# Two sets of search state and four buffers for rectified index products in a sparse-attention encoder layer

## What was changed

The tiles `bis`, `wid` and `bst`, which hold the state of a search, exist twice, and tiles take them in turn. With this the statistics of tile i wait for the mask of tile i-2 in place of i-1, in the dependences of the scheduler and in the semaphore wait. The `rr` buffers are four in place of two, so rectification n waits for the sum of n-4 in place of n-2, again in both places. A scratch area for dynamic DMA is declared smaller.

```diff
+NRR = 4
...
-    nc = bass.Bass("TRN2", target_bir_lowering=False)
+    nc = bass.Bass("TRN2", target_bir_lowering=False, dynamic_dma_scratch_size=1024)
...
-    bst = sb("bst", [128, 9, 6], F32)
-    wid = sb("wid", [128, 2, NITER], F32)
+    bst_r = [sb("bst%d" % j, [128, 9, 6], F32) for j in range(2)]
+    wid_r = [sb("wid%d" % j, [128, 2, NITER], F32) for j in range(2)]
     two = sb("two", [128, 2, NITER], F32)
-    bis = sb("bis", [128, 12], F32)
+    bis_r = [sb("bis%d" % j, [128, 12], F32) for j in range(2)]
...
-    rr = [sb("rr%d" % j, [128, 512], F32) for j in range(2)]
+    rr = [sb("rr%d" % j, [128, 512], F32) for j in range(NRR)]
...
+    def search(i):
+
+        j = 1 if i == S else i % 2
+        return bis_r[j], wid_r[j], bst_r[j]
...
-                if rr_no[key] >= 2:
-                    out.append(("DVE", ("A",) + rr_at[rr_no[key] - 2]))
+                if rr_no[key] >= NRR:
+                    out.append(("DVE", ("A",) + rr_at[rr_no[key] - NRR]))
...
-            return [("DVE", ("A",) + last_idx[i])] + ([("DVE", ("mask", i - 1))] if i != S and i >= 3 else [])
+            return [("DVE", ("A",) + last_idx[i])] + ([("DVE", ("mask", i - 2))] if i != S and i >= 4 else [])
...
     def dve_bracket(ve, i):
+        bis, wid, bst = search(i)
...
         if i != S:
-            ve.wait_ge(*at("mb", S if i == 2 else i - 1))
+            ve.wait_ge(*at("mb", S if i <= 3 else i - 2))
...
-        if no >= 2:
-            ac.wait_ge(*at("sc_", rr_at[no - 2]))
-        e.activation(out=rr[no % 2][:, 0:n], in_=w_bank("dot", key)[:, 0:n], func=AF.Relu, scale=wabs[:, h:h + 1]).then_inc(sig("act_idx", "rr", key), 1)
+        if no >= NRR:
+            ac.wait_ge(*at("sc_", rr_at[no - NRR]))
+        e.activation(out=rr[no % NRR][:, 0:n], in_=w_bank("dot", key)[:, 0:n], func=AF.Relu, scale=wabs[:, h:h + 1]).then_inc(sig("act_idx", "rr", key), 1)
```

More of the change, by code:

```diff
@@ L1317, in dve_sum @@
                     ve.wait_ge(*at("mb", i - 2))
-            e.tensor_scalar(out=dst, in0=rr[no % 2][:, 0:n], scalar1=wsgn[:, 0:1], scalar2=None, op0=ALU.mult).then_inc(sig("dve_idx", "sc_", key), 1)
+            e.tensor_scalar(out=dst, in0=rr[no % NRR][:, 0:n], scalar1=wsgn[:, 0:1], scalar2=None, op0=ALU.mult).then_inc(sig("dve_idx", "sc_", key), 1)
         else:
             ve.wait_ge(*at("sc_", (i, c, h - 1)))
-            e.scalar_tensor_tensor(out=dst, in0=rr[no % 2][:, 0:n], scalar=wsgn[:, h:h + 1], in1=dst, op0=ALU.mult,
+            e.scalar_tensor_tensor(out=dst, in0=rr[no % NRR][:, 0:n], scalar=wsgn[:, h:h + 1], in1=dst, op0=ALU.mult,
                                    op1=ALU.add).then_inc(sig("dve_idx", "sc_", key), 1)
```

## What the kernel has to compute

```python
dots = jnp.einsum('bthd,bsd->bths', q_idx, k_idx).astype(jnp.float32) * (IDX_DIM ** -0.5)
score = jnp.einsum('bths,bth->bts', jax.nn.relu(dots), w_idx.astype(jnp.float32))
score = jnp.where(chunk_admissible(pos_q, pos_k)[None], score, -jnp.inf)
_, sel = lax.top_k(score, n_top)
k_sel = gather(k, sel)
v_sel = gather(v, sel)
...
logits = jnp.einsum('btkgd,btjkd->btkgj', qg, k_sel).astype(jnp.float32) * (B_HEAD_DIM ** -0.5) + bias
p = jax.nn.softmax(logits, axis=-1).astype(v.dtype)
o = jnp.einsum('btkgj,btjkd->btkgd', p, v_sel)
```

## Baseline

| | before |
|---|---|
| median of 3 runs | 1394.11 us |
| profiled execution, own time | 1392.77 us |
| its span, slowest core | 1391.2 us |
| spans of the 8 cores | 1386.1 to 1391.2 us |
| TensorE matmul busy | 997.0 us (72%) |
| ScalarE busy | 980.1 us (70%) |
| VectorE busy | 914.3 us (66%) |
| GpSimd busy | 314.4 us (23%) |
| mean granted TensorE clock | 0.882 to 0.886 of full speed |

### Its profile

The page is one execution under the profiler, slowest core; times in us unless marked ns, Lnnn a source line. Parts: engine busy times, 40 slices in busy tenths (PEclk is TensorE's granted clock), DMA queues, the critical chain, the costliest instruction groups (busy, mean ns, idle before and its releaser), DMA issues.

```text
span 1391.2 us, 27776 instructions; the slowest of 8 cores (1386.1 to 1391.2 us)
## 1 busy us (share of the span) xinstructions
PE 997.0 (72%) x7908; PEld 533.4 (38%) x7908; DVE 914.3 (66%) x2200; ACT 980.1 (70%) x1720; POOL 314.4 (23%) x768
## 2 busy tenths in 40 slices
PE   3056640299989977777877878887878787977766
PEld 3032220167765534343434443433334343433332
DVE  1555577633335777877777887878776787777541
ACT  2045757555555767776878888798979999898864
POOL 2373210055421133222122211211121111120100
PEclk9577555599999988998999999999989999999988
DMA  8743110187712111011011010101010101000000
GB/s 222 253 116 93 44 50 0 50 271 198 198 57 75 54 53 54 19 38 51 16 39 49 9 52 1 54 4 51 1 53 2 46 9 46 8 16 1 16 1 16
DMA packets 61716, 83.10 MB, mean 60 GB/s; under 512 B 19200, under 2 KB 39424, under 8 KB 61568
## 3 DMA queue, kind: packets, MB, share of 16 engines
q1 hardware_dynamic: 61568, 81.33, 19.5%
HBM read 68.15 MB, written 13.09 MB: 58 GB/s over the span
## 4 chain that ended last, share of the span: by engine, by line
PE 45%; ACT 17%; issue 16%; DVE 13%; DMA 4%; POOL 2%; SPq 2%; DVEq 1%; ACTq 0%; POOLq 0%
PE psx L780 7%; ACT sb_mb L1647 6%; ACT sb_P L1655 5%; PE psx L874 4%; PE psx L976 4%; ACT sb_rr L1634 3%; PE psx L978 3%; DVE sb_sc L1321 3%; PE psx L1030 3%; PE psx L1023 3%; PE psx L895 2%; DMA sb_cf<-w_in 2%; PE psx L966 2%; PE psx L967 2%; PE psx L1001 2%
## 5 line engine op out<-in xcount | busy, mean ns | idle before, releaser
L1655 ACT ACTIVATE sb_P<-psx 128x512 bf16<-128x512 f32 x676 | 402.0, 604 | 145.3 <-PE psx L952 57.5
L1379 DVE TENSOR_SCALAR_CACHE_REDUCE sb_mb<-sb_sc,sb_bis 128x1664 bf16<-128x1664 f32 (+13 forms) x159 | 243.7, 1533 | 90.5 <-POOL sb_bis L1767 87.1
L1634 ACT ACTIVATE sb_rr<-psx,sb_wabs 128x512 f32<-128x512 f32 (+4 forms) x376 | 240.7, 645 | 50.9 <-DVE sb_sc L1321 24.3
L1321 DVE SCALAR_TENSOR_TENSOR sb_sc<-sb_rr,sb_wsgn,sb_sc 128x512 f32<-128x512 f32 (+4 forms) x329 | 229.2, 697 | 56.9 <-ACT sb_rr L1634 46.9
L1647 ACT ACTIVATE sb_mb<-sb_sc,sb_bis 128x2464 bf16<-128x2464 f32 (+14 forms) x145 | 209.5, 1445 | 38.6 <-DVE sb_bis L1397 30.3
L780 PE MATMUL psx<-sb_w_in_b,sb_hT 128*128 128x512 bf16 (+2 forms) x800 | 180.9, 373 | 15.8 <-ACT sb_hT L1543 3.5
L895 PE MATMUL psx<-sb_KT,sb_qiT 128*128 128x512 bf16 (+3 forms) x304 | 110.5, 365 | 49.9 <-ACT sb_rr L1634 39.0
L1023 PE MATMUL psx<-sb_KA_ckv,sb_P 128*128 128x129 bf16 x1088 | 107.1, 223 | 44.6 <-ACT sb_P L1655 40.9
L1023 PEld LDWEIGHTS psx<-sb_KA_ckv,sb_P 128*128 128x128 bf16 x1088 | 75.3, 99 | 115.8 <-issue 96.1
L1761 POOL TENSOR_TENSOR sb_bis<-sb_bis,sb_wid 128x1 f32<-128x1 f32 x126 | 47.5, 377 | 306.8 <-DVE sb_bis L1397 306.7
L976 PE MATMUL psx<-sb_qbT,sb_KT 128*128 128x512 bf16 x272 | 109.3, 402 | 7.0 <-DVE sb_mb L1406 5.7
(11 more groups left out here) (236 smaller groups left out, 1835.9 us busy)
## 6 DMA issues: line engine op xcount, KB each, us to landing
sb_xb<-xp SPq DMA_DIRECT2D x32, 512.0 KB, 4.9
y_p<-sb_xb SPq DMA_DIRECT2D x16, 512.0 KB, 2.7
sb_sc<-w_in SPq DMA_DIRECT2D x12, 512.0 KB, 7.6
sb_cf<-c_kidx SPq DMA_DIRECT2D x32, 128.0 KB, 2.5
sb_cf<-c_ckv SPq DMA_DIRECT2D x16, 256.0 KB, 3.6
sb_cf<-c_k SPq DMA_DIRECT2D x16, 256.0 KB, 4.0
sb_cf<-c_v SPq DMA_DIRECT2D x16, 256.0 KB, 5.0
sb_sc<-c_ckv SPq DMA_DIRECT2D x16, 256.0 KB, 3.1
```

Of the source, the lines that this page charges most:

```text
L1321: e.scalar_tensor_tensor(out=dst, in0=rr[no % 2][:, 0:n], scalar=wsgn[:, h:h + 1], in1=dst, op0=ALU.mult, op1=ALU.add).then_inc(sig("dve_i ...
L1379: e.tensor_scalar(out=t["mb"][:, 0:nd], in0=t["sc"][:, 0:nd], scalar1=bis[:, 0:1], scalar2=None, op0=ALU.is_ge, op1=ALU.add, accum_out=bis ...
L1634: e.activation(out=rr[no % 2][:, 0:n], in_=w_bank("dot", key)[:, 0:n], func=AF.Relu, scale=wabs[:, h:h + 1]).then_inc(sig("act_idx", "rr", ...
L1655: e.activation(out=Pt[no % 3][0:f["nk"], :], in_=bank(no % 2)[0:f["nk"], :], func=AF.Exp).then_inc(sig("act_att", "P", no), 1)
```

## Timing with the edit

The edit saved 3.8% of the run time.

The changed kernel takes 1340.53 us (median of 4 runs, 1338.99 to 1342.08), the kernel before 1394.61 us in the same comparison. The ratio is 0.962 with a 95% interval of 0.9598 to 0.9643: 54 us, or 3.8%, are gone.

What follows compares the result with a forecast made beforehand. From about 500 us on, short waits between engines with fixed instruction orders were taken to bind, with no engine saturated. Savings of 4 + 6 + 2 = 12 us off 1394 gave 1382 us, range 1364 to 1399.

Steps and rivals of the forecast that it cites:

- The second state, counted as 4 us: Prompt stages from about 500 us on: matmuls waited for masks only 5.7 us, other work filling gaps; saving 4 us.
- In about five small tiles only.: Early tiles' statistics wait for the previous mask, late ones for index sums; second state helps about five small tiles.
- The four homes, counted as 6 + 2 us: From 500 us on, ScalarE rectifies further ahead, saving 6 us; the last tile's earlier sums bring the end forward 2 us.
- The way to the other side: Counting passes ahead of exponentials and evictions, worse-fitting order: half a microsecond in each of 14 stages, 1401 us; slower 0.16.

## Review

### Why the prediction was wrong

The forecast was 1382 us, 12 us less than before, with a range of 1364 to 1399; the kernel takes 1340.5. The direction was right, the sum was too small by more than a factor of four, and the number of tiles in which the search holds up the next one was wrong.

**Main cause of the outcome.** A search starts when the later of two things is done, the previous tile's mask, which frees the single state, and the tile's own last index sum. The change eased both limits. Before, nine searches (tiles 3 to 11) ran end to end, each set of statistics starting 0.6 to 2.1 us behind the previous tile's mask; in the changed kernel they lap (a search starts up to 15 us ahead of the previous mask) and that stretch shrank from 516.2 to 481.5 us. After it, four tiles waited for their last index sums 3.9 to 12.5 us past the previous mask; in the changed kernel it is 2.3 to 6.7 us, and that stretch shrank from 315.6 to 298.0 us. With the second state alone the kernel took 0.4% less than before, with four homes for the rectified products (the `rr` buffers) alone 1.7% less (1374.68 us), with both 3.8% less.

**The second state, counted as 4 us.** The step read: TensorE waited only 5.7 us for masks, since other work fills such gaps, so 20 us between complete scores and their statistics are worth little. This is the step that failed: a dependence was priced by the wait that carries its name. That wait was 5.5 us after the change as well, while the stretch from mask 2 to mask 11 lost 34.7 us; with four homes alone the wait was 15.6 us. The likely reason is that the order of every engine is planned with the same dependences, so a matmul that needs a late mask is placed late and its wait turns into short gaps with other names; the runs show that the gain needs the new order, but no run follows single matmuls. VectorE's timeline of before held the better measure: the next search starts 0.6 to 2.1 us behind each of nine masks, so the state is hardly ever free in that stretch. By the Trainium skill, "PSUM — Partial Sum Buffer", section "Engine vs sequencer instructions", the queues of ScalarE, VectorE and GpSimd are strictly first in, first out. The trace agrees: with both resources there at run time and the old order kept, complete scores still waited behind the previous mask, and masks 2 and 11 are 516.3 us apart, against 516.2 us before. The Trainium skill, "Perfetto Trace Analysis", section "Optimization Strategy", advises to find the gaps on the engine that is to be sped up and the semaphores that block it there. On TensorE the gaps that end with a mask add up to 5.7 us here, and the stretch gave 34.7 us once the state and the homes were both there.

**"In about five small tiles only."** The count was read off two boundaries, one early (tile 5) and one late (tile 14). In fact the search held up the next one at nine boundaries in a row. For the time, the guess on where it matters was near: with overlap planned up to tile 8 alone the kernel took 1341.01 us, the whole gain. It was not the only place that pays, though: with overlap planned for tile 3 and from tile 9 on it took 1354.46 us, 20 us less than with four homes and one state.

**The four homes, counted as 6 + 2 us, and the sum.** The prediction gave ScalarE's and TensorE's waits for buffers 6 us and an earlier last search 2 us. ScalarE's wait for sums did all but vanish (16.1 to 1.3 us), and TensorE's wait for a freed index bank fell from 32.9 to 13.2 us. Alone the homes gave 20 us by the medians and 24 by the ratio, more than twice the 8 that were counted. It came in the late stretch, which took 291.9 us in place of 315.6; the last mask came at 1321.2 us in place of 1344.19. Adding the parts was wrong as well: 5 us of the second state and 20 to 24 of the homes make 25 to 29, not 54. With four homes and one state, the scores of tile 5 were complete 12 us earlier than before and then waited 26 us for the state; with two states and two homes, the searches could overlap but met sums that were done later, at 594.59 us for tile 5 against 587.29 us in the changed kernel.

**The way to the other side.** The prediction feared that counting passes ahead of exponentials cost half a microsecond in each stage. Searches did become longer: over the nine searches, 481.5 us plus 44.1 us of overlap (net of the gaps) gives 525.6 us of search, against 516.2 less 9.9 us of gaps, 506.3, before. That is 2 us a search. A third of it may have nothing to do with lapping, since with four homes and one state the nine searches took 513.0 us (521.0 less 8.0 us of gaps). It cost less than the overlap gave back.

**Order against run time.** With both resources but the old order the kernel took 1387.49 us (ratio 0.9937), and a bare replanning without new freedom, tried once, moved it by +0.4%. So about five sixths of the gain is in the order that the scheduler could plan. What part of it goes through TensorE's index banks and what through ScalarE's place in line was not separated.

### What to carry to other kernels

In a kernel whose engines follow an order planned at build time, don't price a dependence by the wait that carries its name: measure the period of the resource (start to start, and how soon the next user follows the last), since the plan hides the wait elsewhere. Where a step waits for the later of two resources, and each comes close behind the other, expect the gain of both to exceed the sum of each, and test them alone and together. Before crediting a change of 0.5%, replan once without it: here that alone moved the time by 0.4%.

### What the runs showed of the hardware

One thing was not expected: the records of identical ScalarE instructions are longer on average in the kernels that were planned with four homes. The rectification took a mean of 645 ns before and 680 ns in the changed kernel, the exponential 604 and 625 ns. These are the lines of the page of the changed kernel (busy, mean ns of one, idle before and its main releaser):

```profile
L1667 ACT ACTIVATE sb_P<-psx 128x512 bf16<-128x512 f32 x676 | 418.0, 625 | 115.1 <-PE psx L958 58.6
...
L1645 ACT ACTIVATE sb_rr<-psx,sb_wabs 128x512 f32<-128x512 f32 (+4 forms) x376 | 251.6, 680 | 34.2 <-PE psx L910 16.1
```

With four homes present but the old order they were 648 and 605 ns, so it goes with the order, not with the buffers. The traces show most of what it is: only those records grew that begin before the one ahead of them on ScalarE has ended. The 128x512 rectifications that begin after it took 687 ns in both kernels, those that begin before it 698 ns before and 747 ns in the changed kernel. Right behind an exponential they began on average 81 ns (before) and 152 ns (changed) ahead of its end and took 701 and 757 ns, so they ended 620 and 605 ns behind it. The extra length is thus overlap of two records and no lost time, and ScalarE's busy time fell, from 980.1 to 972.4 us. Why they overlap more in the new order stays open.

The granted clock rose with the shorter span, from 0.882 to 0.886 of full speed to 0.892 to 0.896, and matmul busy time fell by 15.5 us; with the second state alone the clock was 0.870 to 0.878 and the time almost that of before, and with four homes alone it was 0.878 to 0.884 and the time 20 us less. That gives no sign that the clock set the time of these kernels.
